# Dense part entered block by block: three weight units split early, the first two units with the contraction outermost, the two parts written out

## What was changed

Units are counted through both parts, g from 0 to 75. Units 0, 1 and 2 are split during the output projection: ScalarE casts after the squares of blocks 3, 4 and 5, VectorE subtracts in blocks 4, 5 and 6. Unit 2 gets a third buffer in the last two blocks of `mid_hi` and `mid_lo`. The split of `h` is put into the loops of the norm, one block behind the modulation on ScalarE and two behind the multiplies on VectorE. On TensorE, units 0 and 1 are done together in banks 0 to 3 with the contraction block outermost, one block as soon as its low half is there. The loop over the two parts is written out on TensorE, ScalarE and VectorE; the first unit of part 1 is split as any other unit, and what ended part 0 (the last gated add and the last square) moves into the first unit of part 1.

```diff
--- before.py
+++ after.py
@@ -217,6 +217,7 @@
         h_hi, h_lo = dsb("h_hi", [P, KD, T]), dsb("h_lo", [P, KD, T])
         dw_hi, dw_lo = dsb("dw_hi", [P, 2, D]), dsb("dw_lo", [P, 2, D])
         mid_hi, mid_lo = dsb("mid_hi", [P, KF, T]), dsb("mid_lo", [P, KF, T])
+        dw3_hi, dw3_lo = [v[:, KF - 2:KF, :].rearrange("p k t -> p (k t)")[:, 0:D] for v in (mid_hi, mid_lo)]
         sg, mid = hT[:, 0:2, :], hT[:, 2:4, :]
         sqx_d, rstd_d = hT[:, 4:6, :], hT[:, 6, :]
         dense_only.close()
@@ -286,6 +287,9 @@
         y_dst = nc.dram_tensor("y_slots", ((N_LIST - 1) * GRP, D), F32, kind="Internal").ap()
         list_dst = nc.dram_tensor("slot_list", (N_LIST * GRP, 1), F32, kind="Internal").ap()
 
+        def dense_buffers(g):
+            return (dw3_hi, dw3_lo) if g == 2 else (dw_hi[:, g % 2, :], dw_lo[:, g % 2, :])
+
         def dense_half(u):
 
             if u < 2 * KF:
@@ -699,14 +703,30 @@
                     mm.then_inc(y_done, 1)
 
             def ffn(l):
-                with pe.Fori(0, N_DENSE_PARTS) as e:
-                    for u in range(DENSE_UNITS):
-                        pe.wait_ge(dw_split_lo, e * DENSE_UNITS + u + 1)
+                def products(g, bank, h, q, k, a_hi, a_lo, n):
+                    W_hi, W_lo = [v[:, q * P:(q + 1) * P] for v in dense_buffers(g)]
+                    hi, lo = a_hi[:, k, h * HALF:(h + 1) * HALF], a_lo[:, k, h * HALF:(h + 1) * HALF]
+                    for t, (w_, x_) in enumerate(((W_hi, hi), (W_hi, lo), (W_lo, hi))):
+                        mm = pe.matmul(PS[:, bank + h, 0:HALF], w_, x_, start=(k == 0 and t == 0), stop=(k == n - 1 and t == 2))
+                    return mm
+
+                pe.wait_ge(dw_split_lo, 2)
+                for k in range(KD):
+                    pe.wait_ge(h_split_lo, k + 1)
+                    for g in range(2):
+                        for h in range(2):
+                            mm = products(g, 2 * g, h, k, k, h_hi, h_lo, KD)
+                        if k == KD - 1:
+                            mm.then_inc(dense_unit, 1)
+                for e in range(N_DENSE_PARTS):
+                    for u in range(2 if e == 0 else 0, DENSE_UNITS):
+                        g = e * DENSE_UNITS + u
+                        pe.wait_ge(dw_split_lo, g + 1)
                         if u < 2 * KF:
                             c, w = u // 2, u % 2
                             if w == 0:
 
-                                pe.wait_ge(*((mid_done, e * KF + c - 1) if c >= 2 else (acc_done, e * KD + 1)))
+                                pe.wait_ge(*((mid_done, e * KF + c - 1) if c >= 2 else (acc_done, e * KD + (1 if c else -1))))
                             bank, ks, n, a_hi, a_lo = 4 * (c % 2) + 2 * w, range(KD), KD, h_hi, h_lo
                         else:
                             m, j = (u - 2 * KF) // 2, u % 2
@@ -722,12 +742,7 @@
                             bank, ks, n, a_hi, a_lo = 2 * (m % 4), (range(6, KF) if j else range(6)), KF, mid_hi, mid_lo
                         for h in range(2):
                             for q, k in enumerate(ks):
-                                if u == 0 and h == 0:
-                                    pe.wait_ge(h_split_lo, k + 1)
-                                W_hi, W_lo = dw_hi[:, u % 2, q * P:(q + 1) * P], dw_lo[:, u % 2, q * P:(q + 1) * P]
-                                hi, lo = a_hi[:, k, h * HALF:(h + 1) * HALF], a_lo[:, k, h * HALF:(h + 1) * HALF]
-                                for t, (w_, x_) in enumerate(((W_hi, hi), (W_hi, lo), (W_lo, hi))):
-                                    mm = pe.matmul(PS[:, bank + h, 0:HALF], w_, x_, start=(k == 0 and t == 0), stop=(k == n - 1 and t == 2))
+                                mm = products(g, bank, h, q, k, a_hi, a_lo, n)
                         mm.then_inc(dense_unit, 1)
 
             def turn_rows():
@@ -873,6 +888,19 @@
                     act.wait_ge(ssum_done, e * (KD - 1) + (KD - 1) * ROUNDS[2] + m - 2)
                 act.activation(sqx_d[:, m % 2, :] if m else rstd_d, x[:, m, :], ACT.Square).then_inc(squared, 1)
 
+            def split_dense(g):
+                e, u = g // DENSE_UNITS, g % DENSE_UNITS
+                c, a, w = dense_half(u)
+                s_ = SLOT_OF["dense", e * EXP_N + c]
+                act.wait_ge(slot_full[s_], FILL_OF["dense", e * EXP_N + c] * 16)
+                if g != 2:
+                    act.wait_ge(dense_unit, g + 1)
+                act.copy(dense_buffers(g)[0][:, 0:w], ring[:, s_, a:a + w]).then_inc(dw_split_hi, 1)
+
+            def split_h(k):
+                act.wait_ge(h_sample, KD + k + 1)
+                act.copy(h_hi[:, k, :], hT[:, k, :]).then_inc(h_split_hi, 1)
+
             def squares(n):
 
                 act.activation(idle[:], eps[:], ACT.Sqrt)
@@ -884,6 +912,10 @@
                     if m >= 3:
                         act.wait_ge(ssum_done, (KD - 1) * ROUNDS[n] + m - 2)
                     act.activation(sqx[:, m % 2, :] if m else rstd[:], x[:, m, :], ACT.Square).then_inc(squared, 1)
+                    if n == 1 and 3 <= m < 6:
+                        if m == 3:
+                            act.wait_ge(out_sem, 16 * 6)
+                        split_dense(m - 3)
 
             def norm(n):
 
@@ -898,6 +930,12 @@
                     act.wait_ge(hn_done, KD * n + k + 1)
                     act.activation(hT[:, k, 0:T_P], hT[:, k, 0:T_P], ACT.Identity, bias=mod[:, l, 24 * which + k, 0:1],
                                    scale=amod[:, l, which, k, 0:1]).then_inc(h_prompt, 1)
+                    if n == 1 and k:
+                        act.wait_ge(h_prompt, KD * n + k)
+                        split_h(k - 1)
+                if n == 1:
+                    act.wait_ge(h_prompt, KD * (n + 1))
+                    split_h(KD - 1)
 
             def ada_rows(job):
 
@@ -1018,23 +1056,13 @@
                                    scale=g96[:, l, (0 if j < NT else 1):(1 if j < NT else 2)]).then_inc(qk_copied, 1)
 
             def ffn(l):
-                act.wait_ge(h_prompt, KD * (2 * l + 2))
-                for k in range(KD):
-                    act.wait_ge(h_sample, KD * (2 * l + 1) + k + 1)
-                    act.copy(h_hi[:, k, :], hT[:, k, :]).then_inc(h_split_hi, 1)
-                act.wait_ge(out_sem, 16 * 6)
-                with act.Fori(0, N_DENSE_PARTS) as e:
-                    def split(u):
-                        c, a, w = dense_half(u)
-                        s_ = SLOT_OF["dense", c]
-                        act.wait_ge(slot_full[s_], (e * (EXP_N // SLOTS) + FILL_OF["dense", c]) * 16)
-                        act.wait_ge(dense_unit, e * DENSE_UNITS + u + 1)
-                        act.copy(dw_hi[:, u % 2, 0:w], ring[:, s_, a:a + w]).then_inc(dw_split_hi, 1)
-
-                    split(0)
+                for e in range(N_DENSE_PARTS):
                     for u in range(DENSE_UNITS):
-                        if u + 1 < DENSE_UNITS:
-                            split(u + 1)
+                        if e and u == 0:
+                            square_dense(e - 1, KD - 1)
+                        g = e * DENSE_UNITS + u
+                        if 3 <= g + 1 < N_DENSE_PARTS * DENSE_UNITS:
+                            split_dense(g + 1)
                         if u < 2 * KF and u % 2 == 1:
                             c, b0 = u // 2, 4 * (u // 2 % 2)
                             act.wait_ge(dense_unit, e * DENSE_UNITS + 2 * c + 3)
@@ -1048,8 +1076,8 @@
                             act.copy(mid_hi[:, c, :], mid[:, c % 2, :]).then_inc(mid_split_hi, 1)
                         if u > 2 * KF and u % 2 == 0:
                             square_dense(e, (u - 2 * KF) // 2 - 1)
-                    act.activation(idle[:], eps[:], ACT.Sqrt)
-                    square_dense(e, KD - 1)
+                act.activation(idle[:], eps[:], ACT.Sqrt)
+                square_dense(N_DENSE_PARTS - 1, KD - 1)
 
             def split_unit(i, u):
 
@@ -1156,6 +1184,18 @@
                         dve.wait_ge(ssum_done, e * (KD - 1) + (KD - 1) * ROUNDS[2] + m - 1)
                     dve.tensor_tensor(rstd_d, rstd_d, sqx_d[:, m % 2, :], ALU.add).then_inc(ssum_done, 1)
 
+            def split_dense(g):
+                e, u = g // DENSE_UNITS, g % DENSE_UNITS
+                c, a, w = dense_half(u)
+                hi, lo = dense_buffers(g)
+                dve.wait_ge(dw_split_hi, g + 1)
+                dve.tensor_tensor(lo[:, 0:w], ring[:, SLOT_OF["dense", e * EXP_N + c], a:a + w], hi[:, 0:w].bitcast(F32),
+                                  ALU.subtract).then_inc(dw_split_lo, 1)
+
+            def split_h(k):
+                dve.wait_ge(h_split_hi, k + 1)
+                dve.tensor_tensor(h_lo[:, k, :], hT[:, k, :], h_hi[:, k, :].bitcast(F32), ALU.subtract).then_inc(h_split_lo, 1)
+
             def norm(n):
                 dve.wait_ge(rms_done, n + 1)
                 dve.reciprocal(rms[:, 1, :], rms[:, 0, :]).then_inc(rinv_done, 1)
@@ -1163,6 +1203,11 @@
```

(45 more changed lines are left out.)

## The computation

```python
y = concat([attn, pool_out]) @ p['w_out']            # output projection
x = x + g1 * y
h = rms_norm(x, p['g_ffn']) * (1.0 + sc2) + sh2      # norm 1: sum of squares over 1024, then modulation
x = x + g2 * ((silu(h @ wg) * (h @ wu)) @ wd)        # wg, wu: 1024 x 2816, wd: 2816 x 1024
# then layer 1: norm, mixer, top-2-of-8 SwiGLU experts
```

## Where the time went without the edit

| | before |
|---|---|
| time, median of 3 runs | 1835.83 us |
| the profiled execution, its own time | 1831.57 us |
| its span | 1829.9 us |
| mean granted TensorE clock | 0.943 |
| TensorE matmuls, busy | 1663.4 us (91%), x9608 |
| VectorE busy | 767.9 us (42%) |
| ScalarE busy | 663.9 us (36%) |
| share of L730 (dense products) in the chain that ended last | 23% |
| L1032, ScalarE cast of a dense weight unit | x76, mean 934 ns |
| L1493, VectorE low half of a dense weight unit | x76, mean 1085 ns |

### Profiler output for the unedited kernel

How to read it: one execution, slowest core, us unless ns; L and a number is a source line. 1 busy time by engine, 2 the same in 40 slices (tenths; PEclk the granted TensorE clock), 3 DMA queues, 4 the chain that set the end, 5 groups by cost and what they waited for, 6 DMA issues and landing times.

```text
span 1829.9 us, 24322 instructions
## 1 busy us (share of the span) xinstructions
PE 1663.4 (91%) x9608; PEld 1378.3 (75%) x9609; DVE 767.9 (42%) x1139; ACT 663.9 (36%) x949; POOL 115.2 (6%) x158
## 2 busy tenths in 40 slices
PE   5799899699999999989999754999999989999995
PEld 2355567499999999965677654888987767789875
DVE  2142441423333323334371322453338878733384
ACT  3235331322222222234642222442246666632361
POOL 0000200000000000010020021010001101000012
PEclk6899999799999999989999856999999999999997
DMA  8536951122312222110192324563349989933485
GB/s 309 203 139 253 320 196 46 46 92 79 119 47 71 81 99 83 66 43 9 38 321 80 115 75 150 174 216 137 132 149 371 354 302 346 353 129 130 145 324 168
DMA packets 87354, 297.82 MB, mean 163 GB/s; under 512 B 12856, under 2 KB 48612, under 8 KB 62756
## 3 DMA queue, kind: packets, MB, share of 16 engines
q1 hardware_dynamic: 79740, 269.56, 41.9%
q0 software_dynamic: 7472, 26.24, 3.9%
HBM read 267.11 MB, written 28.67 MB: 162 GB/s over the span
## 4 chain that ended last, share of the span: by engine, by line
PE 85%; DMA 4%; ACT 3%; issue 3%; DVE 3%; SPq 2%; POOL 1%; ACTq 0%; POOLq 0%; DVEq 0%
PE PS L816 30%; PE PS L730 23%; PE PS L697 7%; PE PS L557 3%; PE PS L530 3%; PE PS L637 3%; DMA big<-in_ada 2%; PE PS L660 2%; PE PS L500 2%; PE PS L767 2%; PE PS L585 1%; PE PS L649 1%; PE PS L580 1%; PE PS L844 1%; PE PS L777 1%
## 5 line engine op out<-in xcount | busy, mean ns | idle before, releaser
L1417 DVE TENSOR_TENSOR w_lo<-big,w_hi 128x2048 fp32r<-128x2048 f32 (+1 forms) x146 | 307.8, 2116 | 122.8 <-ACT w_hi L1061 120.2
L1061 ACT CAST w_hi<-big 128x2048 fp32r<-128x2048 f32 (+1 forms) x146 | 256.8, 1767 | 82.5 <-PE PS L816 82.5
L816 PE MATMUL PS<-w_hi,hg_hi 128*128 128x512 f32 (+1 forms) x624 | 239.7, 384 | 10.8 <-ACT big L1097 5.7
L816 PE MATMUL PS<-w_lo,hg_hi 128*128 128x512 f32 (+1 forms) x624 | 234.2, 375 | 1.7 <-issue 1.7
L816 PE MATMUL PS<-w_hi,hg_lo 128*128 128x512 f32 (+1 forms) x624 | 234.2, 375 | 0.0
L730 PE MATMUL PS<-h_hi,dw_hi 128*128 128x288 f32 x704 | 209.4, 297 | 18.6 <-DVE dw_lo L1493 18.6
L730 PE MATMUL PS<-h_hi,dw_lo 128*128 128x288 f32 x704 | 209.3, 297 | 0.0
L730 PE MATMUL PS<-h_lo,dw_hi 128*128 128x288 f32 x704 | 209.2, 297 | 0.0
L1032 ACT CAST dw_hi<-big 128x1024 fp32r<-128x1024 f32 (+1 forms) x76 | 70.8, 934 | 284.0 <-PE PS L730 284.0
L1493 DVE TENSOR_TENSOR dw_lo<-big,dw_hi 128x1024 fp32r<-128x1024 f32 (+1 forms) x76 | 82.3, 1085 | 192.5 <-ACT dw_hi L1032 192.4
L730 PEld LDWEIGHTS PS<-h_hi,dw_hi 128*128 128x128 f32 x704 | 133.9, 190 | 19.0 <-issue 19.0
(11 more groups left out here) (216 smaller groups left out, 2408.8 us busy)
## 6 DMA issues: line engine op xcount, KB each, us to landing
big<-in_e_w SPq DMA_DIRECT2D x98, 1024.0 KB, 6.1
big<-in_ada SPq DMA_DIRECT2D x48, 1024.0 KB, 5.8
big<-in_e_w SPq DMA_DIRECT2D x48, 768.0 KB, 6.3
big<-in_w_gu SPq DMA_DIRECT2D x22, 1024.0 KB, 4.8
y_slots<-zeros SPq DMA_DIRECT2D x1, 15360.0 KB, 63.9
big<-in_w_dn SPq DMA_DIRECT2D x8, 1408.0 KB, 5.9
big<-in_w_o SPq DMA_DIRECT2D x8, 1024.0 KB, 8.8
y_slots<-big POOLq DMA_DIRECT2D x3, 1536.0 KB, 6.5
```

Of the source, the lines that this page charges most:

```text
L816: mm = pe.matmul(PS[:, first_bank + t, 0:cols], x_, w_, start=(k == 0 and r == 0), stop=(k == last and r == 2))
L1061: act.copy(w_hi[:, u % 3, 0:w], expert_ring[:, u % MOE_SLOTS, 0:w]).then_inc(hi_done, 1)
L1417: dve.tensor_tensor(w_lo[:, u % 3, 0:w], expert_ring[:, u % MOE_SLOTS, 0:w], w_hi[:, u % 3, 0:w].bitcast(F32), ALU.subtract).then_inc(lo_d ...
```

## Expected

The prediction took TensorE to bound the kernel where the change acts, short of work only twice in the dense part. It summed 10.2 - 0.7 + 4.4 + 2.7 = 16.6 us saved, expecting 1819.2 us, range 1815.5 to 1824.5 us.

## Timing with the edit

Change in run time: -0.89%.

The changed kernel takes 1819.22 us (median of 4 runs, 1813.27 to 1822.84) against 1836.18 us before (4 runs, 1835.56 to 1836.54). The ratio is 0.9911 with a 95% interval of 0.989 to 0.9932, so the gain lies between 12.5 and 20.2 us. The profiled execution took 1813.27 us, its span is 1811.6 us, and its mean granted clock is 0.955 (before: 1831.57, 1829.9 and 0.943).

A forecast was written before the change was run, and what follows sets the result against it.

The forecast's parts named there:

- the entry: Start of the dense part: early weight splits and block by block splits of h let TensorE start about 10.2 us earlier.
- a clock that comes back later: Behind TensorE's earlier start: full clock may return later than the 3.4 us seen; 0.7 us deducted, up to 1.2 us.
- would not starve again: TensorE while h arrives: twelve products per block take 2.9 us at half clock, 1.6 at full, against 1.35 between blocks.
- the pieces of the entry: Dense part's start: moved weight splits and block by block splits of h, forecast together as about 10.2 us.
- the boundary: Between the two dense parts: splitting unit 38 under the last unit removes 4.4 us of pause and about 2.7 us more.
- 2.7 us of half clock: Behind the pause between the parts: 13 products in 2.5 us in place of 21, about 2.7 us saved.
- writing the parts out: Dense loop over two parts: writing it out adds no work; the loop's code showed no idle time on its first pass.
- its own rival: Second dense part: unfetched code starves TensorE's queue, about 32 us, giving 1851 us; chance of slower by over 0.2%: 0.03.
- what follows only shifts: Behind the dense part: the remaining work should only shift in time; no gain or loss counted.

## Review

### Why the prediction was right

The main cause of the measured gain is that TensorE, which bounds this stage, no longer stands still while splits wait in line. In the dense part it was idle 18.6 us before and 3.9 us after, 14.7 us less; the remaining 2.3 us are the clock, with less time at half between the parts and a little more at the entry. Cut at the same instructions, the traces give 9.68 us at the entry (from the first norm multiply to the end of the first two weight units) and 7.27 us from there to the end of the dense part, 16.95 us in all, against 1836.18 - 1819.22 = 17.0 us measured.

The mechanism was right, and each half was shown by itself. That the forecast of 1819.2 us met the measured 1819.22 us so closely is luck: the four runs lie between 1813.27 and 1822.84 us, and the interval of the gain runs from 12.5 to 20.2 us.

Point by point:

- The prediction put the entry at 10.2 us less 0.7 us for a clock that comes back later (up to 1.2 us), so 9.5 us. It measured 9.68 us. The first product stood 3.9 us behind the first norm multiply, where 3.8 us were forecast (355 against 351.17 us), and the granted clock rose from half to full 4.5 us behind it, between the 3.4 and 6 us allowed. With the new entry and the old boundary the kernel took 1823.45 us, 12.1 us under before by the ratio with an interval of 7.9 to 16.5.
- It held that TensorE would not starve again, twelve products per block being more than the 1.35 us between blocks. It didn't: one wait in the whole dense part. With the first two units done in turn, so that a block gives only three products, TensorE waited again before each of the next six blocks (2.0 us in all), the clock stayed at half for about 12 us, and the entry took 5.6 us more.
- It counted the pieces of the entry as one. Taken out one at a time, each costs something: against 19.09 us with all of them and 28.77 us before the change, the entry took 31.34 us with the weight splits left late, 24.70 us with the first two units in turn, and 22.68 us with the splits of `h` left behind the norm. So only without the early weight splits was the whole gain of the entry gone; without either of the others it lost 5.6 or 3.6 of its 9.7 us. No kernel had the early weight splits as its only piece. An estimate: the first product would stand 8.3 us behind the first multiply, as with `h` left behind the norm; three products at half clock last 0.72 us and the low halves then come every 0.68 us, so little waiting follows, and the early weight splits alone would bring some 6 of the 9.7 us. That is not shown.
- It put the boundary at 4.4 us of pause and 2.7 us of half clock, 7.1 us. The stretch became 7.27 us shorter in the profiled pair. With the new boundary and the old entry the kernel took 1830.22 us, 6.1 us under before by the ratio (2.6 to 9.7). The half clock's part isn't fixed, so that the 2.7 us fitted is in part luck: with the pause put back into the changed kernel it was over after 3 us and not six, and the stretch was only 5.65 us longer.
- It held that writing the parts out costs nothing, against its own rival in which TensorE waits some 32 us for new code. Written out alone the kernel took 1834.37 us, 0.9993 (0.9977 to 1.0009) of before, with both pauses in place.
- It held that what follows only shifts. Layer 1 took 1035.6 us in the profiled run before and 1037.3 us in the one after. That difference means nothing: in eight profiled kernels with the same code there it lay between 1035.6 and 1046.2 us, and it doesn't follow the edits.

The profiled pair shows 18.3 us between the spans and not 17, and the profiled execution after is the fastest of its four. The rest is not the change's: 1.58 us that are there already when the output projection begins (280.58 and 279.00 us), ahead of the first changed instruction, 1.47 us in the sum of the norm, -1.7 us in layer 1. The sum of the norm ran faster because the clock was still up when its small products came: the first twelve took 1.15 us in a window at 1.00, where before they took 2.05 us at 0.50. It did so in the kernel with the old entry and the new boundary too (6.75 us against 8.28), so the new entry didn't cause it.

### What to carry to other kernels

At the entry of a stage that the matmul engine bounds, look at what stands in line between the last thing it waits for and its first product: weights that are there early can be prepared in the idle time of the stage before. When data then arrive block by block, give the engine all the work that one block allows (contraction outermost over several accumulators), so that a block lasts longer there than on the engines that make it; a thin start costs its waits and the clock. Take the pieces out one at a time: here one of them carried the others, for with the weight splits left late the entry was longer than before the change (31.3 against 28.8 us), while without either of the others a part of the gain stayed (24.7 and 22.7 us).

### What the runs showed of the hardware

The stretch of dense products behind the entry repeats to a hundredth of a microsecond when nothing interrupts it: 407.10, 407.11, 407.10, 407.11 and 407.11 us in five kernels. With the 4.1 to 4.3 us pause in it, it was 414.38, 414.20 and 412.76 us. So the pause itself is nearly as fixed as the work, and what varies is how long the granted clock stays at half (1.2 GHz) afterwards: 6, 6 and 3 us. One such pause thus moved the time by more than a microsecond between profiled executions. Layer 1, whose length varied by 10 us here, has several stretches at a clock under 1.00 (0.74 between 1000 and 1100 us before, 0.65 after); whether they make its variation was not shown.

At half clock the products with 288 columns started 0.240 us apart, at full clock 0.133 us (in the changed kernel the 3168 products of the dense part took 422.29 us, the first 19 of them at half clock: (422.29 - 19 x 0.24) / 3149). The Trainium skill, in "TensorE: Matmul & The Clock Gate", section "Wait — 56ns, not 53.3ns?", gives for back-to-back matmuls the columns over 1.2 GHz, and the columns over 2.4 GHz plus about 2.5 ns. As estimates from these figures that is 240 ns here at half clock, and the trace agrees, and 122.5 ns at full clock. The trace shows 133 ns, with one weight load for each product, so the measurement decides here; whether the weight loads make the difference was not tested.
